# A hybrid attention layer on eight cores: three places for rounded weights instead of five, two more for raw weights, and later row evacuations

**Profile.** How to read it: one execution, slowest core, us unless ns; L and a number is a source line. 1 busy time by engine, 2 the same in 40 slices (tenths; PEclk the granted TensorE clock), 3 DMA queues, 4 the chain that set the end, 5 groups by cost and what they waited for, 6 DMA issues and landing times.

```text
span 675.3 us, 7059 instructions; the slowest of 8 cores (673.3 to 675.3 us)
## 1 busy us (share of the span) xinstructions
PE 637.6 (94%) x2718; PEld 285.2 (42%) x2718; DVE 188.0 (28%) x396; ACT 164.7 (24%) x323; POOL 54.5 (8%) x85
## 2 busy tenths in 40 slices
PE   5999999999998999999999999999999999976765
PEld 4778878886833333223323333333333333311111
DVE  3764436876435455123101110111011101000000
ACT  5866234227324233111201110111011101000000
POOL 2000000300243432100000000000000000000000
PEclk9999999999998999999999999999999999999999
DMA  7999722266999999999999999999999999999995
GB/s 216 296 298 342 247 82 75 94 218 176 334 295 305 330 317 335 308 325 340 324 325 346 319 336 339 320 340 329 330 332 331 332 341 324 335 334 323 343 330 191
DMA packets 60779, 198.50 MB, mean 294 GB/s; under 512 B 7056, under 2 KB 13984, under 8 KB 60682
## 3 DMA queue, kind: packets, MB, share of 16 engines
q1 hardware_dynamic: 60042, 196.47, 88.4%
q0 software_dynamic: 704, 1.58, 1.2%
HBM read 197.46 MB, written 0.57 MB: 293 GB/s over the span
## 4 chain that ended last, share of the span: by engine, by line
PE 83%; DMA 13%; DVE 1%; SPq 1%; ACT 1%; issue 1%; DVEq 0%; ACTq 0%
PE bank L1369 23%; PE bank L1268 17%; DMA w_raw<-in_w_down 11%; PE bank L1275 8%; PE bank L1253 8%; PE bank L1254 7%; PE bank L1255 7%; PE bank L1284 4%; PE bank L1534 2%; DMA x_raw<-in_xT 2%; PE bank L1487 2%; PE bank L1392 2%; SPq L620 1%; PE bank L1451 1%; PE bank L1506 1%
## 5 line engine op out<-in xcount | busy, mean ns | idle before, releaser
L1369 PE MATMUL bank<-w_raw,x2T 128*66 128x512 f32 x352 | 153.4, 594 | 0.0
L1268 PE MATMUL bank<-w_raw,gated 128*64 128x512 f32 x352 | 87.0, 607 | 22.3 <-DMA w_raw<-in_w_down 21.4
L1253 PE MATMUL bank<-w_hi,acts_hi 128*128 128x512 f32 (+2 forms) x256 | 98.6, 385 | 0.6 <-DVE w_lo L1017 0.6
L1254 PE MATMUL bank<-w_lo,acts_hi 128*128 128x512 f32 (+2 forms) x256 | 96.6, 377 | 0.0
L1255 PE MATMUL bank<-w_hi,acts_lo 128*128 128x512 f32 (+2 forms) x256 | 96.1, 375 | 0.0
L1369 PEld LDWEIGHTS bank<-w_raw,x2T 128*66 128x66 f32 x352 | 47.7, 138 | 104.2 <-issue 104.2
L1268 PE MATMUL bank<-w_raw,x2T 128*64 128x512 f32 x352 | 82.8, 602 | 0.0
L1224 DVE SCALAR_TENSOR_TENSOR conv<-bank,conv_par,conv 128x64 f32<-128x64 f32 x88 | 18.9, 277 | 217.2 <-ACT conv L964 216.8
L1017 DVE TENSOR_TENSOR w_lo<-w_raw,w_hi 128x1024 fp32r<-128x1024 f32 (+1 forms) x48 | 55.5, 1165 | 32.6 <-ACT w_hi L779 32.4
L1268 PEld LDWEIGHTS bank<-w_raw,gated 128*64 128x64 f32 x352 | 21.0, 136 | 86.3 <-DMA w_raw<-in_w_down 60.9
L779 ACT ACTIVATE w_hi<-w_raw 128x1024 fp32r<-128x1024 f32 (+1 forms) x48 | 47.5, 1003 | 37.0 <-PE bank L1255 36.3
(11 more groups left out here) (195 smaller groups left out, 430.7 us busy)
## 6 DMA issues: line engine op xcount, KB each, us to landing
w_raw<-in_w_up SPq DMA_DIRECT2D x176, 512.0 KB, 18.8
w_raw<-in_w_down SPq DMA_DIRECT2D x87, 512.0 KB, 18.9
w_raw<-in_w_in SPq DMA_DIRECT2D x64, 512.0 KB, 12.0
w_raw<-in_w_out SPq DMA_DIRECT2D x32, 512.0 KB, 13.1
x_raw<-in_xT SPq DMA_DIRECT2D x7, 512.0 KB, 11.7
w_raw<-in_w_ckv SPq DMA_DIRECT2D x8, 328.0 KB, 12.1
x_raw<-in_xT SPq DMA_DIRECT2D x2, 256.0 KB, 5.4
resid<-in_xq POOLq DMA_DIRECT2D x1, 512.0 KB, 10.1
```

The source lines that it names most:

```text
L1253: nc.tensor.matmul(o, l_hi, r_hi, start=start, stop=False)
L1254: nc.tensor.matmul(o, l_hi, r_lo, start=False, stop=False)
L1268: ins = nc.tensor.matmul(bank[b][OWN * k:OWN * (k + 1), :], lhs(k), w_raw[slot_of[i]][:, k, :], start=first, stop=last)
L1369: ins = nc.tensor.matmul(bank[b][0:ROWS, :], x2T[:, 2 * j + part, :], w_raw[slot_of[i]][:, part, :], start=j == 0 and part == 0, stop=j == ...
```

**Old kernel.**

| | before |
|---|---|
| time, median of 3 runs | 678.99 us (678.0 to 679.71) |
| the profiled execution: its time, span of its slowest core | 677.13 us, 675.3 us |
| spans of the 8 cores, granted TensorE clock | 673.3 to 675.3 us, 0.996 to 1.000 |
| busy: TensorE, VectorE, ScalarE, GpSimd | 637.6, 188.0, 164.7, 54.5 us |
| read from HBM, mean rate | 197.46 MB, 293 GB/s |
| `w_hi<-w_raw 128x1024` ScalarE, `w_lo` VectorE, mean of one | 1003 ns, 1165 ns |

**Task.**

```python
h = rms_norm(x, norm1_g)
proj = h @ w_in                                  # (512, 2048) @ (2048, 4424)
aq, ak, av, bq, bk, bv, cq, ck, cv, ciq, cik, ciw = jnp.split(proj, SPLIT_POINTS, axis=-1)
# q and k of every group: rms_norm per head
oa = diff_attention(aq, ak, av, bias_a, lam, lam_init, a_subln)       # 4 heads, dense, chunk-causal
ob = sliding_window_attention(bq, bk, bv, bias_b, sinks)              # 8 heads, window 128
oc = dsa_attention(cq, ck, cv, ciq, cik, ciw, bias_c)                 # 4 heads, keys by top-128
x = x + jnp.concatenate([oa, ob, oc], -1) @ w_out
h = rms_norm(x, norm2_g)
g, u = jnp.split(h @ w_up, 2, axis=-1)           # d_ff 5632
x = x + (gelu(causal_dwconv(g, conv_w, conv_b)) * u) @ w_down
```

**Modification.**

`HI_RING` goes from 5 to 3, and with it `AHEAD` from 4 to 2; the 8 KB that come free make the ring of raw weights 21 places instead of 19. The evacuation of the row blocks `cq`, `bq0`, `bq1` moves in the list of steps from behind the block's last tile to the last quarter of the tile after it (`LAST_OF[b] + 1.75`). The norm, scale and turn of `cq` and the turn of the last keys (`bkv`) are put at later tiles, and the place of their buffer joins the weight ring at tile 61 instead of 57.

```diff
--- before.py
+++ after.py
@@ -115,7 +115,7 @@
 OUT_PARTS = [(c, slice(c * BLK, (c + 1) * BLK)) for c in range(COLS - 1)]
 OUT_PARTS += [(COLS - 1, slice(n, n + BLK // 2)) for n in (D - BLK, D - BLK // 2)]
 
-HI_RING = 5
+HI_RING = 3
 AHEAD = HI_RING - 1
 SOFT_RING, PT_RING, OT_RING = 4, 2, 3
 SQ_RING = 8
@@ -125,7 +125,7 @@
 HALO = ROWS - OWN
 
 
-INDEX_END, XQ_BEGIN, A_END, C_END, C_SOFT_END, NAT_END, SOFT_END = 32, 45, 62, 70, 73, 57, 86
+INDEX_END, XQ_BEGIN, A_END, C_END, C_SOFT_END, NAT_END, SOFT_END = 32, 45, 62, 70, 73, 61, 86
 
 
 def group_of(f):
@@ -156,7 +156,7 @@
     put(12.75, ("rstd1q",))
     put(15.75, ("lam",))
 
-    for name, norm, root, scale, turn, apart in (("ckv", 16.25, 17, 17.75, 19, 0.25), ("ak", 24, 25, 26, 28, 0.25), ("bkv", 48, 49.5, 52.5, 56, 0.5)):
+    for name, norm, root, scale, turn, apart in (("ckv", 16.25, 17, 17.75, 19, 0.25), ("ak", 24, 25, 26, 28, 0.25), ("bkv", 48, 49.5, 52.5, 59.25, 1)):
         b = BLOCK[name]
         for n, t in enumerate(W_IN_BLOCKS[b][2]):
             put(norm + apart * n, ("knorm", b, t))
@@ -166,8 +166,10 @@
             put(turn + apart * j, ("kturn", b, j))
     put(17.25, ("iw",))
 
-    for name, norm, scale, turn in (("aq", 40.25, 41.75, 42.5), ("cq", 58.5, 61, 63), ("bq0", 66.5, 69, 71), ("bq1", 74.5, 76.5, 78)):
+    for name, norm, scale, turn in (("aq", 40.25, 41.75, 42.5), ("cq", 59.25, 61.25, 63), ("bq0", 66.5, 69, 71), ("bq1", 74.5, 76.5, 78)):
         b = BLOCK[name]
+        if name in ROW_BLOCKS:
+            put(LAST_OF[b] + 1.75, ("evac", b))
         put(norm, ("qnorm", b))
         put(scale, ("qscale", b))
         put(turn, ("qturn", b))
@@ -253,7 +255,7 @@
             elif q % 2 == 0:
                 steps.append(("mm", i, q // 2))
             if q == 3:
-                if i < IN_TILES and IN_ORDER[i][1] == PAIRS - 1:
+                if i < IN_TILES and IN_ORDER[i][1] == PAIRS - 1 and W_IN_BLOCKS[IN_ORDER[i][0]][0] not in ROW_BLOCKS:
                     steps.append(("evac", IN_ORDER[i][0]))
                 elif OUT_AT + OUT_COLS_AT <= i < UP_AT and (i - OUT_AT - OUT_COLS_AT) % OUT_COL_TILES == OUT_COL_TILES - 1:
                     steps.append(("oevac", (i - OUT_AT - OUT_COLS_AT) // OUT_COL_TILES))
```

**After the run.** The kernel now needs 1.0% more time.

| | before | after |
|---|---|---|
| time, median of 6 runs | 678.57 us (678.0 to 680.08) | 685.43 us (683.49 to 687.9) |
| ratio, 95% interval | | 1.0105 [1.0088, 1.0122] |
| spans of the 8 cores in the profiled execution | 673.3 to 675.3 us | 676.3 to 683.3 us |
| mean granted TensorE clock, lowest core | 0.996 | 0.987 |

The kernel became 6.9 us slower (7.1 by the ratio), where 3.3 us slower was forecast; the time lies in the range.

The account below looks back on a forecast made before the run. The DMA engines, full from about 160 us, bound the kernel, with TensorE's pace before that setting the time. 679.0 + 5.5 (waits) - 1.5 (places) - 0.7 (later turns and evacuations) = 682.3 us, range 677.0 to 687.5.

Parts of the forecast that it names:

- What bounds the kernel: From about 160 us to the end the DMA engines are full; TensorE's pace before that and the bytes left set the time.
- The waits at the sums of squares: At the third and fourth sum-of-squares matmuls, x slices come behind a rounding of weights: stalls of about 1.9 and 2.6 us.
- All added waits: Third and fourth sum-of-squares stalls, plus perhaps 1 us at the first evacuation and the query block's short tiles: 5.5 us later.
- The two places: Two more raw-weight places fetch two 512 KB tiles ahead: 3.2 us saved at most, 1.5 put in the sum.
- The later turns and evacuations: Save TensorE's 1.1 us wait on the softmax and a few tenths beside it; 0.7 us put in the sum.
- The forecast's way to a faster kernel: Stalls fall into time TensorE waits for first x slices anyway, keeping 3.2 and 1.1 us: 674.7 us; faster had chance 0.10.

**Why the prediction was right on the direction and half the size.**

The main cause: with three places (buffers of one tile) for rounded weights and rounding two tiles ahead, ScalarE squares the last slices of x behind a rounding that waits for TensorE. TensorE stands still for 2.08 and 2.78 us at the third and fourth sum of squares (the matmuls that add up the squares of x for its norm), and on six of eight cores its granted clock falls between 30 and 60 us. With x prepared four tiles ahead again, and all else as changed, the loss of 6.9 us turned into a gain of 2.2 us. Point by point:

- **What bounds the kernel.** The forecast said that the DMA engines are full from about 160 us to the end, so that TensorE's pace up to there and the bytes left set the time. This held. TensorE reaches its first query block 10.1 us late on the latest core, and the end is 7.1 us late by the ratio; but when only the later entries in the list of steps (transposes, norms, evacuations) were kept of the change, TensorE was 2.3 us earlier than before at the output projection, inside the full stretch, and the time was the same (ratio 1.0006 [0.9995, 1.0018]).
- **The waits at the sums of squares.** Forecast 1.9 and 2.6 us, measured 2.08 and 2.78. The place and the mechanism were right, and the size nearly so. A first wait, at the second sum of squares, was there before the change too (up to 1.2 us). All added waits were put at 5.5 us. With unread matmuls put into the two waits, which keep the clock up, the latest core reaches the first query block 6.3 us late: that is the effect of the waits without the clock, and 0.9 us of it is still there when x is prepared four tiles ahead.
- **The clock.** This step is missing in the sum. It took a standing TensorE to cost its standing time only. On core 1, the one with the longest span, the granted clock behind the waits is 0.70 to 0.84 in stretches of 5 us, and 328-column matmuls start every 0.27 us instead of every 0.15, the step from the 2.4 GHz level to the 1.2 GHz one; six of eight cores show 0.89 to 0.94 from 30 to 60 us. From the third sum of squares to the fourth the cores whose clock fell there take 14.9 us and the others 13.3 to 13.4, so one fall costs 1.5 to 1.6 us. With 9 and 12 unread matmuls in the two waits the clock stayed at 1.00 from 30 to 60 us on all cores and the time fell from 685.4 to 681.8 us: 3.6 us, more than the 3.1 us by which the forecast was short. The Trainium skill, "TensorE: Matmul & The Clock Gate", section "What's actually happening", has these two levels and says that activity releases the throttle; both the matmul's time and the run with the filled waits agree.
- **The two places.** The two more places for raw weights were forecast to save 3.2 us at most, and half of it, 1.5, was put in the sum, because the transfers were thought to have little backlog near 280 us, so that what was won would be lost there. Nothing was lost there that the runs show: with 21 places the end is 3.0 to 3.2 us earlier than TensorE's lateness says, in all three kernels that have them, and with the two places held back until the keys are done the kernel took 3.9 us more than the change (ratios 1.0162 [1.0122, 1.0201], from two executions, and 1.0105 [1.0088, 1.0122]). By this the term was too small by 1.5 us or more; how much more is not settled.
- **The later turns and evacuations** (transposes, and copies of finished row blocks out of the matmul's result memory). 0.7 us was credited, for a wait of 1.1 us on the softmax that they would save. The wait is gone and so is a clock fall near 210 us, yet nothing came of it, by the first point: the forecast credited a gain of TensorE in a stretch that it had itself called bound by the DMA engines.

With the measured terms: 6.3 us late by the waits, 3.8 more on the latest core (10.1 - 6.3), less 3.2 for the places and 0 for the list, makes 6.9 us. This is no independent proof, as the 3.2 is itself read from the lateness and the times. The 3.8 is mostly the clock: on that core, 5, it fell behind the first wait, 1.72 us there, and again behind the fourth sum of squares, and the first wait is 0.5 us longer than on the others. So the time landed inside the range partly by luck, with errors of opposite sign in the sum: the clock left out and 0.7 us credited for nothing on one side, the places put too low on the other. The forecast's way to a faster kernel, that the waits would fall into time in which TensorE waits for x anyway, did not happen; a gain came only when x was prepared four tiles ahead again, 2.2 us by the ratio.

Not settled: how much of the 0.9 us by which that last kernel's start is still late comes from the rounding two tiles ahead; its waits for the rounded weights' remainders (`w_lo`) are 1.1 to 2.1 us over the cores, before the change 0 to 1.3.

**What to carry to other kernels.**

A look-ahead number often orders more than the buffer that it is named after: before shortening it, list what stands behind the waiting instruction in the same engine's queue, and give it a look-ahead of its own. Count a wait of TensorE for its length and ask what it does to the clock behind it: here a wait of 2 to 3 us cost up to 1.6 us on top. If it can't be removed, put matmuls or later work into it. In a kernel whose transfers fill up for good, as here, ring places count by the bytes that are fetched before that moment, and time won on TensorE behind it gave nothing.

**What the runs showed of the hardware.**

Standing still for 2.08 and 2.78 us was enough to lower the granted clock on some cores and not on others that ran the same instructions: five of eight fell behind the wait of 2.08 us, five behind that of 2.78, and two behind neither. The spans of the six that fell at least once are 679.7 to 683.3 us, of the two others 676.3 and 677.5, so part of the spread between cores is this, and the slowest core sets the time.

The length of the wait alone does not decide it. First waits of 1.08 to 1.19 us at the second sum of squares left the clock at 1.00 on seven cores, and so did waits of up to 1.43 us at the sums of squares in the kernel with the later list entries alone. In the kernel before, a wait of 1.10 us near 212 us, which comes 1.1 us of matmuls after one of 0.61, goes with a lower clock (0.96 over 210 to 250 us) on three of eight cores. These three are among the four slowest of it, but that this made them slow is not shown: with the wait and the fall gone the kernel took the same time.
